# Causal mask of the scores: an add by VectorE in place of identity products on TensorE

## The chip, the cores and the metric

The kernel runs on one core of a Trainium2 chip. The metric is the device time of one execution, in microseconds (us); less is better. Rows from a trace come from one profiled execution of the kernel. The engines are called as the rows call them: PE (TensorE's matmuls), PEld (its weight loads), DVE (VectorE), ACT (ScalarE), POOL (GpSimd) and SP (SyncE).

## The reference

One step of a decoder layer for 1024 prompt tokens and 8 sample tokens. Every prompt token goes through six softmax heads with a forget gate ("fox") and six stick-breaking heads ("sb"), each 64 wide, and through a recurrent branch; a gated feed-forward part follows. Only the two attention functions bear on the change:

```python
def fox_attention(q, k, v, f_q, f_k, qpos, kpos):
    ...
        s = s + (jnp.swapaxes(fqb, 1, 2)[..., :, None] - fk_t[..., None, :])
        mask = kpos[None, :] <= qp[:, None]
        p = jax.nn.softmax(jnp.where(mask, s, -jnp.inf), axis=-1)
...
def stick_breaking_attention(q, k, v, qpos, kpos):
    ...
        z = jnp.einsum('bqhd,bkhd->bhqk', qb, k, preferred_element_type=jnp.float32) * scale
        mask = kpos[None, :] < qp[:, None]
        log_fail = jnp.where(mask, jax.nn.log_sigmoid(-z), 0.0)
```

## The kernel before

The work is written out by hand for each engine; semaphores tie the engines together, and every engine takes its instructions in the written order.

**Units.** The prompt's attention is cut into 72 units `u`, each for a pair of heads `t`, a block of 128 queries `qb` and a stretch `c` of at most 512 keys. Units 0 to 35 (`HALF_U` is 36) are the fox pairs, 36 to 71 the sb pairs. A pair has 12 units: one for each of `qb` 0 to 3, two for each of `qb` 4 to 7. The unit with `c == qb // 4` holds the block on the diagonal (`ends(u)`); there are 48 of these. Fox pairs take that stretch last of its two, sb pairs first.

**Steps.** All engines run a loop over steps `g`. In step `g` PE transposes the weights of unit `g - 3` (`turn`, L2409), computes the scores of unit `g` (`scores_of`, L2387 and for fox L2391), runs a slot of projection products (`dense`, L2326) where there is one, and multiplies unit `g - 4` with its values (`values`, L2427). Between these it runs small products for the 8 sample tokens and for the recurrence (`aux`; L2441, L2483, L2346 and L2476 among them), whose results leave one bank of PSUM before the next one may enter.

**Scores.** The scores of a unit lie in two of four banks (`score_bank(u)`), so that PE may write unit `g + 2` only when unit `g` has been read. For a diagonal unit PE adds the mask: per head one product of an identity in bf16 with a 128x128 mask of zeros and -1e30 (`ident_b`, `mk`; L2396). The semaphore `f_s` then tells that the unit's scores are there.

**Fox units.** DVE reads the scores (`take_scores`, L1098: negated copy to `pr`, with the row's least value), ACT takes exponentials (`exponentials`, L1947), DVE divides by the sum (`normalise`, L1106 and L1109, one step later), and PE's `turn` waits for that. With two stretches both units' turns wait for the second's `normalise`.

**Sb units.** ACT reads the scores twice (`odds`, L1959 and L1965: two sigmoids), DVE multiplies along the keys (`break_stick`, L1121 and L1125, one step later), and PE's `turn` waits for that.

**What else DVE does in a step:** `mix_low` (L1332), `split` of a projection weight into two parts (L984), `reduce` (L1029 and L1031, two passes over four pages of the sample tokens' key cache, some 3.4 us, in fox steps alone), the accumulation of `aux` products (L1249, L1251), and steps of the recurrence (`lru_step`, L1268 to L1313). ACT evicts the projections (L1806 to L1813) and the transposed weights (`take_turned`, L1940).

Of the kernel before, what the change touches and what calls it, by code (L numbers as in the profile page):

```python
# [8 lines left out]
BF16 = mybir.dt.bfloat16  # L9
# [3 lines left out]
P = 128  # L13


def hybrid_step(nc, i, o):
# [29 lines left out]
    with ExitStack() as ctx:  # L46
# [3 lines left out]
        def sem(name):  # L50
            return ctx.enter_context(nc.semaphore(name))
# [14 lines left out]
        ident = sb("ident", [P, P])  # L66
# [22 lines left out]
        def sbA(name, shape, dt=F32):  # L89
            return stA.enter_context(nc.sbuf_tensor(name, shape, dt))  # L90
# [3 lines left out]
        RWS = 4 + 2 * NB  # L94
        smp_rows = sbA("smp_rows", [RWS, W + 1])
        mk = sbA("mk", [P, 2, P], BF16)
        ident_b = sbA("ident_b", [P, P], BF16)
        bfg = sbA("bfg", [H, 1])
        lg_smp = sbA("lg_smp", [H, NB])
        f_min = sbA("f_min", [P, 4, 2, 2])  # L100
# [35 lines left out]
        qT = sbA("qT", [P, 2 * WT, SEQ])  # L136
        kT = sbA("kT", [P, 2, SEQ])
# [5 lines left out]
        f_rq = stF.enter_context(nc.sbuf_tensor("f_rq", [P, SEQ], F32R))  # L143
        f_rk = stF.enter_context(nc.sbuf_tensor("f_rk", [P, SEQ], F32R))
# [194 lines left out]
        u_pm = sem("u_pm")  # L339
        d_pm = sem("d_pm")  # L340
        d_ev = sem("d_ev")
        a_sn = sem("a_sn")
        v_c = sem("v_c")
        v_g = sem("v_g")
# [27 lines left out]
        f_s = sem("f_s")  # L372
# [35 lines left out]
        def tile_no(kind, x):  # L408
            return IN_TILES.index((kind, x))

        UNITS = [(t, qb, c) for t in range(NP2) for qb in range(TT)
                 for c in (range(qb // 4 + 1) if t < WT else reversed(range(qb // 4 + 1)))]
        NU = len(UNITS)
        UP = NU // NP2
        HALF_U = WT * UP
# [3 lines left out]
        def width(u):  # L419
            t, qb, c = UNITS[u]  # L420
            return min(512, (qb + 1) * P - 512 * c)

        def ends(u):
            t, qb, c = UNITS[u]
            return c == qb // 4

        def opens(u):
            return u == 0 or UNITS[u - 1][0:2] != UNITS[u][0:2]
# [4 lines left out]
        def step_of(u):  # L433
            return TT * UNITS[u][0] + UNITS[u][1]
# [18 lines left out]
        at = PRE  # L453
# [10 lines left out]
        for n in range(7, NIN):  # L464
            u = NCH * (n - 1) - 1
# [28 lines left out]
        for n in range(NSET):  # L494
            g = V_AT + n + n // NPG
            BEFORE[g], AFTER[g] = "fv%d" % n, "sv%d" % n
        for bg in range(2):
            g = V_AT + (NPG + 1) * bg + NPG
# [6 lines left out]
        at = PRE  # L505
# [29 lines left out]
        def score_bank(u):  # L535
            return ps[:, u % 2 * 2:u % 2 * 2 + 2]
# [122 lines left out]
        block = ctx.enter_context(nc.Block())  # L659
# [286 lines left out]
        def _(dve):  # L946
# [3 lines left out]
            nc.vector.scalar_tensor_tensor(out=c_rows, in0=c_rows, scalar=1.0, in1=c_half,  # L950
                                           op0=ALU.add, op1=ALU.mult).then_inc(s_csil, 1)
            dve.wait_ge(s_const, 2)
            nc.vector.tensor_copy(ident_b[:], ident[:])
            nc.vector.tensor_copy(mk[:], mask_f[:])
            nc.vector.memset(psB[:, 2], 0.0)
            nc.vector.memset(gate_w[:], 0.0).then_inc(s_gw0, 1)
# [17 lines left out]
            V = nc.vector  # L974
# [44 lines left out]
            for n in range(NRING):  # L1019
                last = V.memset(k_page[:, n, :, W:W + 1], 1.0)  # L1020
# [64 lines left out]
            V.tensor_copy(lg_out[:, 0:TT], ps_val[:, 0:TT * H].rearrange("p (t h) -> p t h", h=H))  # L1085
            V.tensor_copy(lg_out[0:NB, TT], ps_val[0:NB, TT * H:TT * H + H]).then_inc(s_fp, 1)

            def take_scores(u):

                t, qb, c = UNITS[u]  # L1090
                r, n = step_of(u) % 4, width(u)
                dve.wait_ge(f_s, u + 1)
                if pr_before(u) is not None:
                    dve.wait_ge(t_m, 2 * TURN["u", pr_before(u)] + 2)
                if c:
                    dve.wait_ge(f_m, u)
                for hd in range(2):
                    last = V.tensor_scalar(pr[:, halves(u)[hd], 0:n], score_bank(u)[:, hd, 0:n], -1.0, f_min[:, r, hd, 0:1] if c else None,  # L1098
                                           ALU.mult, ALU.min, accum_out=f_min[:, r, hd, c:c + 1])
                last.then_inc(f_m, 1)  # L1100
# [223 lines left out]
            def mix_low(n):  # L1324

                t, qb, c = UNITS[HALVES[n]]
                half = slice(qb // 4 * 512, qb // 4 * 512 + 512)
                dve.wait_ge(v_h, n + 1)
                dve.wait_ge(v_e, n + 1)
                last = n == len(HALVES) - 1  # L1330
                hi = acts_hi[:, t, half].bitcast(F32) if last else qT[:, t, half]
                V.tensor_tensor(acts_lo[:, t, half] if last else mix_lo[:], mix_lo[:].bitcast(F32), hi, ALU.subtract).then_inc(v_l, 1)  # L1332
# [12 lines left out]
            for g in range(NU + V_LAG):  # L1345
                decode_step(g)
                if g in LO_AT:
                    mix_low(LO_AT[g])
                if HALF_U < g <= NU:
                    break_stick(g - 1)  # L1350
                if g == HALF_U:
                    dve.wait_ge(f_s, HALF_U)
                    V.memset(stick[:, :, SEQ:SEQ + 1], 1.0).then_inc(s_fz, 1)
                if g < HALF_U:
                    take_scores(g)
                for n in SPLIT_AT.get(g, ()):
                    split(n)
                if 1 <= g <= HALF_U and ends(g - 1):
                    normalise(g - 1)
                if AFTER.get(g) == "level":  # L1360
                    take_level()
                for r in RED_AT.get(g, ()):
                    reduce(r)
                take_after(g)
                lru_step(g)
                if g == NU - 5:
                    dve.wait_ge(s_pm, DENSE_END)
                    for m in range(2):
                        g_split(m, m, 1)
                    V.tensor_copy(acts_hi[:, 0:2 * WT, SEQ:TOK], d_out[:]).then_inc(o_l, 1)  # L1370
                    dve.wait_ge(o_l, 1)
                    V.tensor_tensor(acts_lo[:, 0:2 * WT, SEQ:TOK], d_out[:], acts_hi[:, 0:2 * WT, SEQ:TOK].bitcast(F32), ALU.subtract).then_inc(o_l, 1)
# [356 lines left out]
        def _(act):  # L1729
# [9 lines left out]
            at = 0  # L1739
# [12 lines left out]
            for n in range(3):  # L1752
                r = min(P, NVD - n * P)
# [197 lines left out]
            def odds(u):  # L1951

                t, qb, c = UNITS[u]
                x, n = step_of(u) - WT * TT, width(u)
                nk = (qb + 1) * P
                act.wait_ge(f_s, u + 1)
                act.wait_ge(t_m, 2 * TURN["u", pr_before(u)] + 2)
                a, b = halves(u)
                A.activation(pr[:, a:b + 1, 0:n], score_bank(u)[:, :, 0:n], ACT.Sigmoid)  # L1959
                if opens(u) and x >= 2:  # L1960
                    act.wait_ge(b_w, max(v for v in range(u) if step_of(v) == step_of(u) - 2) - HALF_U + 1)
                elif x == 0:
                    act.wait_ge(s_fz, 2)
                at = SEQ - nk + 512 * c
                A.activation(stick[:, x % 2 * 2:x % 2 * 2 + 2, at:at + n], score_bank(u)[:, :, 0:n], ACT.Sigmoid, scale=-1.0).then_inc(b_z, 1)  # L1965
# [30 lines left out]
            for u in range(PRE):  # L1996
                evict(u)
                if u in ADA_AFTER:
                    n = ADA1 + ADA_AFTER[u]
# [76 lines left out]
            for c in range(1, NJ):  # L2076
                at = [AT[tt] for tt in TILES[c - 1]]
# [149 lines left out]
            for n, tt in enumerate(YORDER):  # L2227
                rows = P if tt < TT else NB
# [10 lines left out]
        def _(pe):  # L2239
            pe.wait_ge(s_ident, 1)  # L2240
            pe.wait_ge(s_csil, 2)
            for k in range(KT):
                last = nc.tensor.transpose(psT[:, 0, k * NC:(k + 1) * NC], c_rows[:, k * P:(k + 1) * P], ident[0:NC, 0:NC])
# [43 lines left out]
            at = 0  # L2287
# [3 lines left out]
            for n in range(3):  # L2291
                r = min(P, NVD - n * P)
                last = nc.tensor.transpose(psT[:, 0, n * P:n * P + r], vec_rows[0:r, 3 + n], ident[0:r, 0:r])
# [76 lines left out]
            def scores_of(u):  # L2370

                t, qb, c = UNITS[u]
                n, fox = width(u), t < WT
                if (qb, c) == (0, 0):
                    pe.wait_ge(s_pe, tile_done("k", t))
                    if fox:
                        pe.wait_ge(s_fl, 128 if t < 2 else 192)
                if 2 <= u < HALF_U + 2:
                    pe.wait_ge(f_m, u - 1)
                elif u >= 2:  # L2380
                    pe.wait_ge(b_z, u - HALF_U - 1)
                rows, keys = slice(qb * P, qb * P + P), slice(512 * c, 512 * c + n)
                bank = score_bank(u)
                diag = ends(u)
                for hd in range(2):
                    r = slice(HD * hd, HD * hd + HD)
                    last = nc.tensor.matmul(bank[:, hd, 0:n], qT[r, t, rows], kT[r, t % 2, keys], start=True, stop=not fox and not diag)  # L2387
                if fox:
                    for hd in range(2):
                        r = slice(64 * hd + 32 * (t % 2), 64 * hd + 32 * (t % 2) + 4)  # L2390
                        last = nc.tensor.matmul(bank[:, hd, 0:n], f_rq[r, rows], f_rk[r, keys], start=False, stop=not diag,  # L2391
                                                tile_position=(64 * hd + 32 * (t % 2), 0))
                if diag:
                    at = qb % 4 * P
                    for hd in range(2):
                        last = nc.tensor.matmul(bank[:, hd, at:at + P], ident_b[:], mk[:, 0 if fox else 1], start=False, stop=True)  # L2396
                last.then_inc(f_s, 1)

            def turn(u):
# [96 lines left out]
            for u in range(PRE):  # L2496
# [10 lines left out]
                if u in ADA_AFTER:  # L2507
                    n = ADA1 + ADA_AFTER[u]
# [385 lines left out]
```

## Time and profile before

| | |
|---|---|
| median of 3 runs | 1471.54 us (1470.44 to 1477.34) |
| the profiled execution: device time | 1471.51 us |
| its span, first to last instruction | 1469.9 us |
| the attention steps | about 149 to 625 us of the span |
| PE's busy time | 1416.4 us of the span (96%) |
| mean granted TensorE clock | 0.987 of full speed |

The span is what the rows show; the device time is 1.6 us longer. In a row, "x" is the number of instructions, and a bracket at its end holds the idle time of the engine before it, in us, and what ended it. PE's rows can overlap: a matmul starts before the one ahead of it has ended.

### The profile page before, as it was taken

Reading aid. Unit: us, or ns where it says so; the run is one execution under the profiler, and the core shown is the slowest. Engines: PE = TensorE matmul, PEld = TensorE weight load, DVE = VectorE, ACT = ScalarE, POOL = GpSimd, SP = SyncE. Lnnn points to the kernel's source line nnn. Section 1 sums busy time; section 2 is a strip of 40 time slices with the busy share of each in tenths; the row PEclk is TensorE's granted clock in tenths of the full one; section 3 lists DMA queues with packets and bytes.
Section 4 is the critical chain, followed back from the end, with each engine's and each line's share of the span. In section 5 each row is a group of like instructions: output and inputs, shape, how many; then the busy total and the mean of one; then the engine's idle time right before and its main releaser. Section 6 shows DMA issues by size and latency. Waiting matters only on the chain.

```text
span 1469.9 us, 28339 instructions
## 1 busy us (share of the span) xinstructions
PE 1416.4 (96%) x11044; PEld 1261.0 (86%) x11044; DVE 1000.8 (68%) x1715; ACT 528.3 (36%) x1001; POOL 183.2 (12%) x188
## 2 busy tenths in 40 slices
PE   5999999999999999899999999999999999999997
PEld 3878877676556787699999999999999999999996
DVE  3406798995565655864588777677767767667777
ACT  2212344454454574724452223131222313222233
POOL 0333000000000000002201212021111202111105
PEclk8999999899999999999999999999999999999998
DMA  9975855554873011541022111111121112112112
GB/s 339 303 242 153 256 179 180 185 182 152 272 224 112 23 52 37 194 130 45 30 73 65 44 50 38 51 58 30 58 65 52 44 44 58 30 58 65 52 33 115
DMA packets 167883, 160.64 MB, mean 109 GB/s; under 512 B 12428, under 2 KB 146420, under 8 KB 167745
## 3 DMA queue, kind: packets, MB, share of 16 engines
q1 hardware_dynamic: 135138, 141.15, 30.5%
q10 hardware_dynamic: 30566, 17.50, 4.1%
q8 instruction: 88, 1.44, 0.4%
q0 software_dynamic: 2048, 0.20, 0.2%
q14 instruction: 43, 0.34, 0.1%
HBM read 142.25 MB, written 13.79 MB: 106 GB/s over the span
## 4 chain that ended last, share of the span: by engine, by line
PE 77%; DVE 11%; issue 4%; ACT 3%; DMA 2%; SPq 2%; POOL 0%; DVEq 0%; ACTq 0%
PE ps L2682 26%; PE ps L2709 16%; PE ps L2326 12%; PE ps L2529 5%; PE ps L2723 3%; PE ps L2387 2%; DVE k_page L1029 2%; PE ps L2427 2%; PE ps L2409 2%; DVE pr L1098 1%; PE ps L2441 1%; PE ps L2249 1%; PE ps L2640 1%; DVE stick L1121 1%; PE ps L2812 1%
## 5 line engine op out<-in xcount | busy, mean ns | idle before, releaser
L2709 PE MATMUL ps<-g_buf,w_hi 128*128 128x258 f32 x1280 | 207.1, 284 | 0.0
L2326 PE MATMUL ps<-acts_hi,w_hi 128*128 128x344 f32 (+1 forms) x552 | 183.3, 332 | 1.9 <-DVE w_lo L984 0.9
L2709 PEld LDWEIGHTS ps<-g_buf,w_hi 128*128 128x128 f32 x1280 | 177.1, 190 | 1.1
L2326 PE MATMUL ps<-acts_hi,w_lo 128*128 128x344 f32 (+1 forms) x552 | 176.7, 320 | 0.0
L2326 PE MATMUL ps<-acts_lo,w_hi 128*128 128x344 f32 (+1 forms) x552 | 176.6, 320 | 0.0
L2124 ACT ACTIVATE w_hi<-w_raw 128x512 fp32r<-128x512 f32 x143 | 89.9, 629 | 240.7 <-PE ps L2709 192.3
L1614 DVE SCALAR_TENSOR_TENSOR resT<-ps,modT,resT 128x512 f32<-128x512 f32 x160 | 120.2, 751 | 74.2 <-PE ps L2709 73.3
L1524 DVE TENSOR_TENSOR w_lo<-w_raw,w_hi 128x512 fp32r<-128x512 f32 x143 | 114.8, 804 | 24.6 <-ACT w_hi L2124 24.4
L2709 PE MATMUL ps<-g_buf,w_lo 128*128 128x258 f32 x640 | 129.7, 284 | 0.0
L2682 PE MATMUL ps<-acts_hi,w_hi 128*128 128x258 f32 x608 | 123.1, 284 | 1.4 <-issue 1.4
L2682 PE MATMUL ps<-acts_hi,w_lo 128*128 128x258 f32 x608 | 122.9, 284 | 0.0
L2682 PE MATMUL ps<-acts_lo,w_hi 128*128 128x258 f32 x608 | 122.7, 283 | 0.0
L2326 PEld LDWEIGHTS ps<-acts_hi,w_hi 128*128 128x128 f32 (+1 forms) x552 | 101.8, 185 | 16.2 <-issue 13.4
L2326 PEld LDWEIGHTS ps<-acts_hi,w_lo 128*128 128x128 f32 (+1 forms) x552 | 101.8, 184 | 1.7
L2326 PEld LDWEIGHTS ps<-acts_lo,w_hi 128*128 128x128 f32 (+1 forms) x552 | 101.9, 185 | 1.5
L2709 PEld LDWEIGHTS ps<-g_buf,w_lo 128*128 128x128 f32 x640 | 98.9, 189 | 0.0
L2682 PEld LDWEIGHTS ps<-acts_hi,w_hi 128*128 128x128 f32 x608 | 94.6, 190 | 1.8 <-issue 1.6
L2682 PEld LDWEIGHTS ps<-acts_lo,w_hi 128*128 128x128 f32 x608 | 94.4, 190 | 0.0
L2682 PEld LDWEIGHTS ps<-acts_hi,w_lo 128*128 128x128 f32 x608 | 94.2, 189 | 0.0
L2682 PE MATMUL ps<-t_hi,w_hi 128*128 128x258 f32 x456 | 92.1, 283 | 0.9 <-DVE u_c L1569 0.9
L2682 PE MATMUL ps<-t_lo,w_hi 128*128 128x258 f32 x456 | 92.1, 284 | 0.0
L2682 PE MATMUL ps<-t_hi,w_lo 128*128 128x258 f32 x456 | 91.8, 282 | 0.0
(370 smaller groups left out, 2921.3 us busy)
## 6 DMA issues: line engine op xcount, KB each, us to landing
w_ada<-in_w_ada SPq DMA_DIRECT2D x12, 2048.0 KB, 9.3
w_raw<-in_w_up SPq DMA_DIRECT2D x44, 512.0 KB, 5.1
k_page<-in_cache_fox_k SPq DMA_DIRECT2D x64, 192.0 KB, 3.1
k_page<-in_cache_sb_k SPq DMA_DIRECT2D x64, 192.0 KB, 2.9
k_page<-in_cache_fox_v SPq DMA_DIRECT2D x64, 192.0 KB, 2.9
k_page<-in_cache_sb_v SPq DMA_DIRECT2D x64, 192.0 KB, 3.6
w_raw<-in_w_down SPq DMA_DIRECT2D x40, 256.0 KB, 2.8
w_raw<-in_w_in ACTq DMA_DIRECT2D x15, 512.0 KB, 5.3
```

The lines of the kernel that those rows point to most:

```text
L1029: V.tensor_tensor(pages, pages, row, ALU.mult).then_inc(s_km, 1)
L1524: V.tensor_tensor(wq_lo[:, at], raw_of(p, name), wq_hi[:, at].bitcast(F32), ALU.subtract).then_inc(w_s, 1)
L1614: V.scalar_tensor_tensor(out=res[:, 2 * h:2 * h + 2, 0:QP], in0=bank[:, :, 0:QP], scalar=modT[:, 5 * KT + m, 0:1], in1=res[:, 2 * h:2 * h ...
L2124: A.activation(wq_hi[:, Q[p, name] % 4], raw_of(p, name), ACT.Copy).then_inc(w_c, 1)
L2326: last = nc.tensor.matmul(bank[0:cols, 0:CH], w[:, n % 2, k, 0:cols], a[:, k, c * CH:(c + 1) * CH], start=k == 0 and w is w_hi and a is ac ...
L2387: last = nc.tensor.matmul(bank[:, hd, 0:n], qT[r, t, rows], kT[r, t % 2, keys], start=True, stop=not fox and not diag)
L2409: last = nc.tensor.transpose(psT[:, hd, b * P:b * P + P], pr[:, halves(u)[hd], b * P:b * P + P], ident[:])
L2427: last = nc.tensor.matmul(ps_val[r, qb % 4 * P:qb % 4 * P + P], tok[:, t % 2, kb, r], pt[:, u % 2, hd, b * P:b * P + P], start=opens(u) an ...
L2529: last = nc.tensor.matmul(out_bank(c, m)[:, 0:b - a], w, act[:, k, a:b], start=k == 0 and w is hi and act is acts_hi, stop=k == KT - 1 and ...
L2682: last = nc.tensor.matmul(bank[:, c], w[:, at, k], a[:, k, c * QC:(c + 1) * QC], start=opens_ and k == 0 and w is wq_hi and a is hi, stop= ...
L2709: last = nc.tensor.matmul(bank[:, c], w[:, k, cols], g_buf[:, k, n, at_:at_ + QC], start=k == 0 and w is hi and n == 0, stop=k == 1 and w ...
L2723: last = nc.tensor.matmul(bank[:, c], w[:, at, k], a[:, ks.start + k, (2 * h + c) * QC:(2 * h + c + 1) * QC], start=name[2] == "1" and k = ...
```

## The change

The identity products with the mask are gone from `scores_of`, and so is `ident_b`. DVE has a new function, `mask_scores`, which adds the mask to the diagonal 128 columns of both heads in PSUM, in one instruction that reads and writes the scores' own banks. A new semaphore, `m_s`, tells that it is done. For fox units it stands at the head of `take_scores`, which waits for it; for sb units it stands in the step's loop ahead of `break_stick`, and ACT's `odds` waits for it.

```diff
+            def mask_scores(u):
+
+                at = UNITS[u][1] % 4 * P
+                block, mask = score_bank(u)[:, :, at:at + P], mk[:, 0:1] if u < HALF_U else mk[:, 1:2]
+                dve.wait_ge(f_s, u + 1)
+                V.tensor_tensor(block, block, mask.to_broadcast([P, 2, P]), ALU.add).then_inc(m_s, 1)
+
             def take_scores(u):
...
+                if ends(u):
+                    mask_scores(u)
+                    dve.wait_ge(m_s, masked(u))
                 dve.wait_ge(f_s, u + 1)
...
+                if HALF_U <= g < NU and ends(g):
+                    mask_scores(g)
                 if HALF_U < g <= NU:
                     break_stick(g - 1)
...
-                act.wait_ge(f_s, u + 1)
+                act.wait_ge(m_s, masked(u)) if ends(u) else act.wait_ge(f_s, u + 1)
...
-                if diag:
-                    at = qb % 4 * P
-                    for hd in range(2):
-                        last = nc.tensor.matmul(bank[:, hd, at:at + P], ident_b[:], mk[:, 0 if fox else 1], start=False, stop=True)
                 last.then_inc(f_s, 1)
```

The order of the instructions shows where the new one stands. First DVE in fox step 13 (`ps` are the scores in PSUM, `[waits ...]` the semaphores that a row waits for), before:

```order
L1098 TENSOR_SCALAR pr,f_min<-ps 128x256 [waits t_m,f_s,d_d]
L1098 TENSOR_SCALAR pr,f_min<-ps 128x256
L1106 RECIPROCAL f_inv<-f_sum 128x2 [waits f_e]
L1109 TENSOR_SCALAR pr<-pr,f_inv 128x128 [waits f_r]
L1109 TENSOR_SCALAR pr<-pr,f_inv 128x128
```

and with the change (L1111 is the former L1098, L1119 and L1122 the former L1106 and L1109):

```order
L1096 TENSOR_TENSOR ps<-ps,mk 128x2x128 [waits f_s,d_d]
L1111 TENSOR_SCALAR pr,f_min<-ps 128x256 [waits t_m,f_s,m_s]
L1111 TENSOR_SCALAR pr,f_min<-ps 128x256
L1119 RECIPROCAL f_inv<-f_sum 128x2 [waits f_e]
L1122 TENSOR_SCALAR pr<-pr,f_inv 128x128 [waits f_r]
```

One instruction more stands ahead of the unit's own reading and of the division for the unit before. Second, DVE in sb steps 68 to 70, from step 68's `mix_low` on, before:

```order
L1332 TENSOR_TENSOR mix_lo<-mix_lo,qT 128x512 [waits v_e,v_h]
L1121 SCALAR_TENSOR_TENSOR stick<-stick,ones 128x513 [waits b_z]
...
L1304 SCALAR_TENSOR_TENSOR misc<-lru,misc 128x1032 [waits r_s]
...
L1308 TENSOR_TENSOR lru<-lru,misc 128x1032 [waits r_s]
L1309 SCALAR_TENSOR_TENSOR misc<-lru 128x1024 [waits r_d]
...
L1313 COPY lru_cols<-misc 128x9 [waits r_d]
L1121 SCALAR_TENSOR_TENSOR stick<-stick,ones 128x513 [waits b_z,r_d]
```

and with the change (L1345 is the former L1332, L1134 the former L1121, L1317 to L1326 the former L1304 to L1313):

```order
L1345 TENSOR_TENSOR mix_lo<-mix_lo,qT 128x512 [waits v_e,v_h]
L1096 TENSOR_TENSOR ps<-ps,mk 128x2x128 [waits f_s]
L1134 SCALAR_TENSOR_TENSOR stick<-stick,ones 128x513 [waits b_z]
...
L1317 SCALAR_TENSOR_TENSOR misc<-lru,misc 128x1032 [waits r_s]
...
L1321 TENSOR_TENSOR lru<-lru,misc 128x1032 [waits r_s]
L1322 SCALAR_TENSOR_TENSOR misc<-lru 128x1024 [waits r_d]
...
L1326 COPY lru_cols<-misc 128x9 [waits r_d]
L1096 TENSOR_TENSOR ps<-ps,mk 128x2x128 [waits f_s,r_d]
L1134 SCALAR_TENSOR_TENSOR stick<-stick,ones 128x513 [waits b_z]
```

The masks of units 68 and 70 come behind whatever DVE has to do first in those steps, and ACT's `odds` of the two units come behind the masks.

## Rows read from the trace of the kernel before

**Rows 1.** The page's first part: busy time of engines over the whole span.

```profile
PE 1416.4 (96%) x11044; PEld 1261.0 (86%) x11044; DVE 1000.8 (68%) x1715; ACT 528.3 (36%) x1001; POOL 183.2 (12%) x188
```

**Rows 2.** Busy time by stretches of the attention steps; the first line names the columns.

```profile
core 0: us, PE busy (x) PEld busy (x) DVE busy (x) ACT busy (x) POOL busy (x), PEclk, DMA share, GB/s
161.20:201.00 39.80, 39.18 (x265) 31.56 (x263) 38.55 (x67) 16.60 (x42) 0.00 (x0) 1.00 0.80 247
233.00:287.60 54.60, 50.22 (x354) 37.00 (x353) 53.52 (x93) 22.79 (x56) 0.00 (x0) 0.91 0.60 185
289.80:341.70 51.90, 50.81 (x381) 38.50 (x380) 48.20 (x93) 27.42 (x66) 0.00 (x0) 1.00 0.54 168
345.00:370.00 25.00, 24.91 (x196) 14.85 (x196) 11.04 (x27) 9.86 (x22) 0.00 (x0) 1.00 0.60 185
```

**Rows 3.** Line L2396, the mask products: ns min/median/max, first and last start.

```profile
L2396 PE MATMUL ps<-mk,ident_b x96: 219/229/314, 149.8 to 602.7; 128*128 128x128 bf16 x96
```

**Rows 4.** PE in order of time (start us, us): a mask pair and what follows.

```profile
194.91 0.29 PE L2396 MATMUL ps<-mk,ident_b 128*128 128x128 bf16 x2
195.00 0.41 PE L2326 MATMUL ps<-acts_hi,w_hi 128*128 128x344 f32 x1
...
594.37 0.28 PE L2396 MATMUL ps<-mk,ident_b 128*128 128x128 bf16 x2
594.59 0.44 PE L2427 MATMUL ps<-w_raw,tok 128*64 128x128 f32 x4
```

**Rows 5.** DVE in order of time: adds that read PSUM; two rows in dependence.

```profile
121.28 0.20 DVE L971 TENSOR_TENSOR modT<-ps,vecT 128x36 f32<-128x36 f32 x1 [4.16 <-PE ps L2255]
...
191.67 0.15 DVE L1106 RECIPROCAL f_inv<-f_sum 128x2 f32<-128x2 f32 x1
191.86 1.02 DVE L1109 TENSOR_SCALAR pr<-pr,f_inv 128x640 f32<-128x640 f32 x2
...
366.31 0.56 DVE L1251 TENSOR_TENSOR d_acc<-d_acc,ps 128x384 f32<-128x384 f32 x1 [2.98 <-PE ps L2441]
```

**Rows 6.** PE in order of time: five of its waits for DVE.

```profile
192.93 0.44 PE L2409 MATMUL ps<-ident,pr 128*128 128x128 f32 x2 [0.62 <-DVE pr L1109]
...
272.09 0.44 PE L2409 MATMUL ps<-ident,pr 128*128 128x128 f32 x2 [2.06 <-DVE pr L1109]
...
332.06 0.33 PE L2409 MATMUL ps<-ident,pr 128*128 128x128 f32 x1 [0.38 <-DVE pr L1109]
...
400.79 0.44 PE L2483 MATMUL ps<-ident,d_acc 128*128 128x128 f32 x2 [1.37 <-DVE d_acc L1251]
...
452.58 0.51 PE L2441 MATMUL ps<-k_page,scores 128*6 128x385 f32 x4 [2.05 <-DVE d_acc L1251]
```

**Rows 7.** Waits from 149 to 625 us: total us, times, longest us.

```profile
PEld ps L2441 <- DVE d_acc L1251: 5.8, 8, 2.3
```

**Rows 8.** Steps 61 and 68 to 72 in order of time: ACT, DVE, PE.

```profile
546.27 0.60 ACT L1959 ACTIVATE pr<-ps 128x512 f32<-128x512 f32 x1
...
594.69 0.81 ACT L1959 ACTIVATE pr<-ps 128x768 f32<-128x768 f32 x1
...
547.67 0.17 DVE L1313 COPY lru_cols<-lru 128x9 f32<-128x9 f32 x1
...
596.32 2.34 DVE L1121 TENSOR_TENSOR_SCAN stick<-stick,ones 128x513 f32<-128x513 f32 x2
...
606.69 1.23 DVE L1308 TENSOR_TENSOR lru<-lru,misc 128x1032 f32<-128x1032 f32 x1 [2.95 <-ACT lru L1904]
...
549.09 0.49 PE L2346 MATMUL ps<-ident,smpT 128*8 128x128 f32 x3
...
614.48 1.51 PE L2409 MATMUL ps<-ident,pr 128*128 128x128 f32 x8 [3.08 <-DVE pr L1125]
```

**Rows 9.** Two stretches in the columns of rows 2.

```profile
273.70:283.90 10.20, 10.17 (x48) 6.83 (x47) 9.96 (x22) 3.58 (x9) 0.00 (x0) 0.50 0.68 203
454.60:458.00 3.40, 3.40 (x22) 2.76 (x22) 3.26 (x6) 1.19 (x2) 0.00 (x0) 0.50 0.00 0
```

More of the change, by code:

```diff
@@ L96, in hybrid_step @@
         mk = sbA("mk", [P, 2, P], BF16)
-        ident_b = sbA("ident_b", [P, P], BF16)
         bfg = sbA("bfg", [H, 1])
@@ L341, in hybrid_step @@
         d_ev = sem("d_ev")
+        m_s = sem("m_s")
         a_sn = sem("a_sn")
@@ L425, in ends, with masked @@
             return c == qb // 4
+        def masked(u):
+            return sum(1 for v in range(u + 1) if ends(v))
         def opens(u):
@@ L952, in _ @@
             dve.wait_ge(s_const, 2)
-            nc.vector.tensor_copy(ident_b[:], ident[:])
             nc.vector.tensor_copy(mk[:], mask_f[:])
@@ L2383, in scores_of @@
                 bank = score_bank(u)
-                diag = ends(u)
                 for hd in range(2):
                     r = slice(HD * hd, HD * hd + HD)
-                    last = nc.tensor.matmul(bank[:, hd, 0:n], qT[r, t, rows], kT[r, t % 2, keys], start=True, stop=not fox and not diag)
+                    last = nc.tensor.matmul(bank[:, hd, 0:n], qT[r, t, rows], kT[r, t % 2, keys], start=True, stop=not fox)
                 if fox:
@@ L2390, in scores_of @@
                         r = slice(64 * hd + 32 * (t % 2), 64 * hd + 32 * (t % 2) + 4)
-                        last = nc.tensor.matmul(bank[:, hd, 0:n], f_rq[r, rows], f_rk[r, keys], start=False, stop=not diag,
+                        last = nc.tensor.matmul(bank[:, hd, 0:n], f_rq[r, rows], f_rk[r, keys], start=False, stop=True,
                                                 tile_position=(64 * hd + 32 * (t % 2), 0))
-                if diag:
-                    at = qb % 4 * P
-                    for hd in range(2):
-                        last = nc.tensor.matmul(bank[:, hd, at:at + P], ident_b[:], mk[:, 0 if fox else 1], start=False, stop=True)
                 last.then_inc(f_s, 1)
```

## The prediction, made before the changed kernel ran

> **What bounds the kernel now.** I read four views in this order. First the page's busy shares [rows 1]: PE 96%, DVE 68%. Taken over the whole span they say that work should leave PE for DVE. That average mixes stages, so next the busy time by stretches of the attention steps [rows 2]. The reader is to see three stretches of fox steps in which DVE is the full engine: 38.55 of 39.80 us, 53.52 of 54.60, 48.20 of 51.90. PE has idle time in the second (50.22 of 54.60). In the fourth, from 345 us, it is the other way round: PE 24.91 of 25.00, DVE 11.04. So attention alternates between two bounds, and a mask is worth something else in each. Third, PE's waits [rows 6]: each DVE-bound stretch ends in a wait of PE for a division (L1109) or, later, for an accumulation of `aux` products (L1251; eight such waits of L2441 sum to 5.8 us [rows 7]). What DVE gets on top ahead of such a wait, PE pays in full. Last, the order of time in the sb steps 61 and 68 to 72 [rows 8], where ACT's and DVE's recurrence work stands around the new adds.
>
> **What PE gets back.** The 96 products show 229 ns each [rows 3], 22 us in all. But matmuls overlap; what counts is how much later the next one starts. A pair ahead of `dense` takes 195.00 - 194.91 = 0.09 us, a pair ahead of `values` 594.59 - 594.37 = 0.22 us [rows 4]. Of the 48 pairs, 32 have `dense` or a transpose behind them and 16 have `values`: 32 x 0.10 + 16 x 0.22 = 6.7 us. This is the most that can come back, a third of the busy time. It comes back only where PE itself sets the pace. By the units' steps these are the fox units 7, 9, 11, 19, 29, 31, 33 (0.3 + 0.2 + 0.65 us with the mixed successors), the sb units 36 to 38 and four from 40 to 46 (0.8), and those from 49 to 66 without 56, 60 and 61 (1.15): **about 3.1 us**. The rest only lengthens waits for DVE.
>
> **What DVE pays for one mask.** No row of before adds into PSUM in place. The nearest are two adds that read PSUM: 0.20 us for 36 columns and 0.56 for 384 [rows 5], so 1.03 ns a column and about 0.16 fixed: 256 columns take 0.42 us. In fox units the instruction behind must wait for it; the row of such a pair is L1106 and L1109, where the second starts 191.86 - 191.67 = 0.19 us after the first of 0.15, so 0.04 more. **p = 0.46 us.** Bounds: 0.36 if the add overlaps its neighbours, as the successive instructions there mostly do, and 0.75 if writing back to PSUM costs a further pass of some 0.3 us. I take the middle, being an interpolation between two rows of nearly the same form. The Trainium skill's "VectorE: DVE Perf Modes", section "The DRAIN you can't avoid", says that a semaphore between two instructions costs nothing extra; these rows show 0.04 us. By the page 48 masks would be cheaper by some 2 us on DVE, which changes no sign here.
>
> **Where those masks lie ahead of a wait of PE** (unit numbers; diagonal units run 0 to 3, 5, 7, 9, 11 in each dozen of a fox pair):
> - up to 192.93: units 2, 3 and 5, 3p. Those of 0 and 1 lie in DVE's waits for its first pages.
> - 233 to 272: units 13, 14, 15, 17, 4p.
> - 290 to 332: units 21, 23 to 27, 6p, less 0.2 as the scores come sooner.
> - three single ones ahead of later waits (373, 400.79 and 460 us): units 35, 39, 48, 3p less 0.2.
>
> Together 16p - 0.4 = **7.0 us**. The other masks go into DVE's idle time: in 345 to 370 us it has 14 of 25 us free [rows 2].
>
> **Sb masks that hold ACT.** `odds` used to wait for PE alone and now waits for DVE's queue too. In most steps DVE is free and `odds` comes 0.2 to 0.9 us later, with several us of room before `turn` (three steps behind). Two places have no room [rows 8]:
> - Step 61: DVE ends `lru_step` at 547.84 (547.67 + 0.17), mask to 548.3, so `odds` moves from 546.27 to about 548.34. ACT's eviction behind it moves with it, and PE's L2346 (549.09) waits for that: **0.8 us**.
> - Steps 68 to 70: DVE is free for unit 68's mask only at 596.32, so `odds` moves from 594.69 to 596.8, by 2.1. ACT has no gap until its L1904, for which DVE's L1308 at 606.69 waits (2.95 us); this slides by 2.1 too. Unit 70's mask stands behind that `lru_step` and adds 0.46 ahead of `break_stick`, for which PE's `turn` at 614.48 already waits 3.08 us: **2.5 us**.
>
> Here the new wait is the cost, not the add: queued behind ACT's waiting `odds` are evictions and the recurrence's activations. The removed cast of `ident_b` at the kernel's start gives nothing, since PE and the first loads are later than DVE there. After step 72 nothing changes.
>
> **The clock.** After the 2.06 us wait at 272.09 PE's granted clock is 0.50 of full from 273.7 to 283.9, that is 1.2 in place of 2.4 GHz; after the 2.05 us wait at 452.58 it is 0.50 from 454.6 to 458.0 [rows 6, 9]. After the 0.62 us wait at 192.93 it stays 1.00 [rows 2]. The change makes longer waits: 0.62 + 1.4 = 2.0 at 192.93, 0.38 + 2.6, up to 2.9, at 332.06, and 1.37 + 0.46 = 1.8 at 400.79. I count two new falls of the shorter kind. PE is 3.40 of 3.40 us busy in that one, so half of it, 1.7 us, is lost: **3.4 us** for two. In the longer one DVE is full (9.96 of 10.20), and the clock costs nothing there.
>
> **The sum.** 7.0 + 0.8 + 2.5 - 3.1 = +7.2 us, with the clock +10.6. The profiled execution took 1471.51 us, as good as the median of the runs (1471.54): 1471.5 + 10.6 = **1482 us**. Its own range, with p from 0.40 to 0.55 and one to three falls, is 1478 to 1487. About half a per cent (7.4 us) is what a measurement of this kernel can tell from no change, so slower begins at 1478.9.
>
> **Rivals.**
> - *No new fall of the clock*: the waits grow, the clock holds. For it: waits of DVE-bound stretches may be split over several small ones, such as the transposes ahead of 332.06. 1471.5 + 7.2 = 1478.7, within the bound. 22%.
> - *The add in PSUM costs double*: p = 0.75. For it: no row shows such a write. Against: the two adds that read PSUM go at 1 ns a column, so nothing there points to a second pass. 16 x 0.3 = 4.8 more and another fall: 1489. 12%.
> - *The delay is swallowed*: waits of PE at these places may have further causes that end just as late (L1251 waits, the pages' DMA in the first stretches), so that half of the 16p and one sb place are lost: 1471.5 + 3.5 + 0.8 - 3.1, or up to 1474.5. 10%.
> - *PE is the bound throughout*: every mask is hidden by DVE's free third, all 6.7 us come back: 1464.8 us, not slower than before. For it stand the whole-span shares [rows 1]; it decides where DVE's stretches keep more than 0.46 us of slack per mask. Against it: rows 2, where DVE has 1.1 us free of 54.6. 6%. The Trainium skill's "Perfetto Trace Analysis", section "Identifying the Most-Contended Engine", has the engine with the highest occupancy optimised first, which would be PE; the same page warns that matmul busy time is a bad measure, and under "Optimization Strategy" that a kernel can have several regimes. The stretches here agree with the warnings.
>
> The forecast itself keeps 50%. Slower by over 0.5%: 0.45 of the forecast's 0.50, the double price's 0.12 and 0.07 of the rival at the bound, together 0.64. Same: 0.05 and 0.15 of these two, 0.10 of the swallowed delay and half of the last, 0.33. Faster: the other half, 0.03. The range for 8 in 10, from the swallowed delay to the double price, is 1474 to 1489 us.
>
> **What would show it.** L2396 is gone and a DVE line has 48 instructions of about 0.42 us: this tells p. PE's waits for DVE near 193, 272, 332 and 400 us are longer by 1.4, 1.8, 2.6 and 0.5. Two stretches more at a granted clock of 0.50 follow them. `odds` of units 61 and 68 start 2 us later against their scores, and PE's `turn` near the end of attention waits over 5 us in place of 3.08. Past attention everything is shifted by one constant. The prediction is wrong if the adds take 0.7 us, if PE's waits for L1109 grow by much less than p for each mask, or if PE's fall of clock is absent or lands where PE has most to do.

## The result and the profile after

| | before | with the change |
|---|---|---|
| median of 4 runs | 1473.45 us (1470.44 to 1477.34) | 1488.62 us (1488.15 to 1490.79) |
| ratio, 95% interval | | 1.0088 (1.0059 to 1.0116) |
| profiled execution, span | 1469.9 us | 1489.2 us |
| mean granted TensorE clock | 0.987 | 0.979 |

The change makes the kernel slower by 0.88%, about 13 us (9 to 17). The prediction was 1482 us within 1474 to 1489. The ratio on record is not the quotient of the two medians, which is 1.0103 (15.2 us). In later sessions the kernel before ran from 1468 to 1484 us, so kernels are compared by ratios to runs of before on the same chip, not by single times.

The page's first part and the new line, for [rows 1, 3]:

```profile
PE 1425.9 (96%) x10948; PEld 1268.1 (85%) x10948; DVE 1018.6 (68%) x1762; ACT 528.9 (36%) x1001; POOL 184.0 (12%) x188
L1096 DVE TENSOR_TENSOR ps<-ps,mk x48: 423/432/433, 156.1 to 631.9; 128x256 f32<-128x256 f32 x48
```

An add that reads and writes PSUM takes 0.43 us. The shares on the page hardly move: PE 96%, DVE 68%, as before. Whoever reads only these sees nothing. PE has 96 instructions fewer and is still busy 9.5 us longer; its granted clock is lower.

PE in order of time with the change: one wait that lies elsewhere now, and three that answer to waits of [rows 6], the second of them at the end of the fox stretches.

```profile
176.63 0.65 PE L2341 MATMUL ps<-acts_hi,w_hi 128*128 128x344 f32 x1 [1.66 <-DVE w_lo L987]
...
282.75 0.69 PE L2419 MATMUL ps<-ident,pr 128*128 128x128 f32 x2 [2.06 <-DVE pr L1122]
...
347.44 0.77 PE L2419 MATMUL ps<-ident,pr 128*128 128x128 f32 x5 [0.41 <-DVE pr L1122]
...
416.88 0.55 PE L2493 MATMUL ps<-ident,d_acc 128*128 128x128 f32 x3 [1.92 <-DVE d_acc L1264]
```

The row at 282.75 answers to 272.09 of before, 347.44 to 332.06, 416.88 to 400.79. PE is 10.7, 15.4 and 16.1 us late at these rows, yet the waits are 2.06, 0.41 and 1.92 us, before 2.06, 0.38 and 1.37. **A wait need not be longer where the delay is large**: PE itself was late, partly from waits further ahead and partly from half clock, so it met DVE's delay instead of waiting for it. How late the instruction is against its twin tells the delay; the length of its wait does not.

The busy times of the fox stretch between PE's waits for the divisions of units 11 and 27: of before (235.57 is the wait ahead of rows 6's 272.09), and of the change.

```profile
235.57:332.06 96.49, 92.06 (x664) 68.12 (x664) 92.67 (x161) 46.36 (x114) 0.00 (x0) 0.95 0.59 183
```

```profile
244.34:347.44 103.10, 94.65 (x639) 69.75 (x639) 97.53 (x172) 46.69 (x114) 0.00 (x0) 0.90 0.56 170
```

The third pair of numbers is DVE. The stretch grew by 6.61 us: DVE is busy 4.86 us longer (eleven masks, 11 x 0.43 = 4.7) and idle 5.57 us in place of 3.82. The idle time that came on top is at two masks which wait for PE's scores:

```profile
301.37 0.43 DVE L1096 TENSOR_TENSOR ps<-ps,mk 128x256 f32<-128x256 f32 x1 [2.60 <-PE ps L2405]
...
313.29 0.43 DVE L1096 TENSOR_TENSOR ps<-ps,mk 128x256 f32<-128x256 f32 x1
313.76 0.75 DVE L1111 TENSOR_SCALAR_CACHE_REDUCE pr<-ps,f_min 128x512 f32<-128x512 f32 x1
...
337.56 0.43 DVE L1096 TENSOR_TENSOR ps<-ps,mk 128x256 f32<-128x256 f32 x1 [0.88 <-PE ps L2405]
```

At the first DVE had waited 2.11 us in the trace of before, ended by the mask product; at the second not at all:

```profile
289.76 0.62 DVE L1098 TENSOR_SCALAR_CACHE_REDUCE pr<-ps,f_min 128x384 f32<-128x384 f32 x1 [2.11 <-PE ps L2396]
```

Both waits of the change come 5 to 8 us behind stretches in which PE had half its clock:

```profile
282.30:295.90 13.60, 13.15 (x57) 9.11 (x58) 13.32 (x26) 4.55 (x10) 0.00 (x0) 0.50 0.73 229
323.20:330.10 6.90, 6.90 (x34) 4.22 (x32) 6.73 (x13) 3.82 (x12) 0.00 (x0) 0.51 0.78 247
```

The first of these answers to the 10.20 us of before [rows 9]; the second is new. Another new fall, 3.4 us from 418.8 on, stands behind the wait at 416.88. In all PE had half clock for 48 us between the first scores and the end of attention, before for 20 us.

ACT and PE in order of time at the two sb places of [rows 8]:

```profile
566.74 0.60 ACT L1974 ACTIVATE pr<-ps 128x512 f32<-128x512 f32 x1 [2.08 <-DVE ps L1096]
615.68 0.81 ACT L1974 ACTIVATE pr<-ps 128x768 f32<-128x768 f32 x1 [2.09 <-DVE ps L1096]
```

```profile
568.23 0.49 PE L2361 MATMUL ps<-ident,smpT 128*8 128x128 f32 x3 [0.66 <-ACT lru L1821]
620.93 0.88 PE L2419 MATMUL ps<-ident,pr 128*128 128x128 f32 x3 [4.55 <-ACT w_raw L1955]
```

ACT waits for the mask by name, and PE then for ACT: 0.66 us where it had none, and 4.55 us in place of 2.25 at the transposes of unit 67, whose row before was:

```profile
599.95 1.06 PE L2409 MATMUL ps<-ident,pr 128*128 128x128 f32 x8 [2.25 <-DVE pr L1125]
```

The wait of 4.55 us is for the eviction of an earlier unit's transposes, which stood in ACT's queue behind the waiting `odds`.

**How late PE is, by stretches.** Each PE instruction of before has its twin in the other trace. The table tells by how many us the twin falls further behind within a stretch (times of before's trace; one profiled execution for each kernel, so an entry also holds that execution's own clock). The kernels are those of the experiments below.

| kernel | ahead of 149 | 149-233 | 233-342 | 342-390 | 390-410 | 410-530 | 530-560 | 560-640 | 149-640 |
|---|---|---|---|---|---|---|---|---|---|
| the change | 6.2 | 2.5 | 7.0 | 0.1 | 1.9 | 0.8 | 0.6 | 2.2 | 14.9 |
| fox_dve | 0.9 | 0.5 | 6.3 | 0.6 | 0.0 | 1.2 | 0.0 | 0.0 | 8.6 |
| sb_dve | 0.4 | 1.0 | 0.2 | 0.1 | 1.7 | -0.5 | 0.6 | 2.5 | 5.7 |
| no_mask | 4.0 | 0.3 | -0.1 | -1.0 | 0.0 | 0.5 | -0.1 | -0.2 | -0.7 |
| both | 3.1 | 0.6 | 7.6 | 2.1 | 0.3 | 0.3 | 0.8 | 2.3 | 14.1 |
| three_on_pe | 5.0 | 1.8 | 6.9 | 1.9 | 0.3 | -0.5 | -0.1 | -0.6 | 9.7 |
| hybrid | 8.2 | 0.8 | 1.8 | -0.3 | 0.0 | -0.8 | -0.1 | 0.4 | 1.8 |
| rest | 4.1 | 2.6 | 6.7 | 0.3 | 0.3 | 0.4 | 0.7 | 2.0 | 12.9 |
| spare_add | 3.3 | -0.1 | 5.1 | 0.7 | 0.0 | 1.2 | 0.0 | -0.5 | 6.3 |
| after_fill | 8.1 | 1.2 | 8.3 | 0.0 | 2.7 | 1.1 | 0.6 | 2.8 | 16.7 |
| before_fill | 4.0 | 0.8 | 1.3 | 0.0 | 0.1 | 0.2 | 0.0 | 0.4 | 2.8 |

The first column is not the change's doing: ahead of any mask, kernels whose start is that of before are 0.4 to 8.2 us behind too. Nearly all of it arises in the first 50 us. Of the change's 6 us, half comes from 33 us on, where PE has half clock (36.5 to 46.8 us of its own time). The other 3 us come from 20 to 25 us, and the granted clock does not show them: it reads 1.00 there, yet the sixteen products of L2255 (now L2270) that took 1.88 us before (from 21.39 us) take 3.48 (from 21.80). Why they do is not shown.

Behind 640 us the change gets 1.9 us back, 1.6 of them where before had a fall near 1448 us that is not in its trace.

### The profile page after: what moved, and what is told of

It is laid out like the page before. It is cut to its first block, busy times and chain, and to the rows that moved or that the text cites. A ratio compares the mean times of both kernels' runs of the same rounds, so it can differ in the third digit from the quotient of the medians.

```text
span 1489.2 us, 28212 instructions
## 1 busy us (share of the span) xinstructions
PE 1425.9 (96%) x10948; PEld 1268.1 (85%) x10948; DVE 1018.6 (68%) x1762; ACT 528.9 (36%) x1001; POOL 184.0 (12%) x188
## 4 chain that ended last, share of the span: by engine, by line
PE 79%; DVE 10%; issue 4%; ACT 3%; DMA 2%; SPq 2%; ACTq 0%; POOL 0%; DVEq 0%
PE ps L2692 26%; PE ps L2719 16%; PE ps L2341 12%; PE ps L2539 5%; PE ps L2733 3%; PE ps L2401 3%; PE ps L2437 2%; PE ps L2419 2%; DVE k_page L1032 1%; PE ps L2451 1%; PE ps L2264 1%; DVE pr L1111 1%; PE ps L2650 1%; DMA w_ada<-in_w_ada 1%; PE ps L2822 1%
```

## The experiments

**One kind of heads at a time.** Products and adds are chosen by unit. The cut is against the change, and the identity products of before are put back with it (for `sb_dve` the condition is `u >= HALF_U`):

```diff
+        def by_dve(u):
+            return ends(u) and (u < HALF_U)
...
-                if ends(u):
+                if by_dve(u):
                     mask_scores(u)
...
+                diag = ends(u) and not by_dve(u)
...
+                if diag:
+                    at = qb % 4 * P
+                    for hd in range(2):
+                        last = nc.tensor.matmul(bank[:, hd, at:at + P], ident_b[:], mk[:, 0 if fox else 1], start=False, stop=True)
```

> The mask by DVE for the 24 diagonal fox units alone; sb units keep the products on PE. Theory (DVE's queue): in the profile after, PE fell behind by some 10 us between 149 and 373 us of before's time, where DVE is full; this kernel has all of that and nothing of the sb part: about 1481 us (1478 to 1484), with falls of the granted clock after the same waits as in the profile after. Rival 1 (what counts is ACT's new wait in sb units): within 3 us of before. Rival 2 (the 6 us that PE lost ahead of 45 us belong to the change, and not to that one execution): the profile shows them here only if the start is the cause, and the start is here as before, so about 1475 to 1478 would be left.

Measured: 1.0053 (1.0030 to 1.0076), 7.8 us; 8.6 us of delay in attention, 6.3 of it from 233 to 342 us. The theory's place is right, its size a little high; the fall of the clock near 177 us did not come. Rival 1 falls, since the interval begins above 3 us. Rival 2 is answered by the table's first column: 0.9 us here, so the 6 us belonged to one execution.

> The mask by DVE for the 24 diagonal sb units alone; fox units keep the products on PE. Theory: single masks ahead of the waits near 401 and 460 us (0.5 us), step 61 (0.8 us), steps 68 to 70 (2.5 us), one or two more falls of the clock (1.7 us each), less 1.9 us that PE gets back: about 1475 us (1473 to 1478). Rival 1 (ACT's wait decides): 1480 us and more, most of the loss. Rival 2 (sb masks hidden): 1469.5 us.

Measured: 1.0026 (1.0000 to 1.0051), 3.8 us; 5.7 us of delay in attention, at the places named: 390 to 410, 530 to 560 and 560 to 640 us. Both rivals' times lie just beyond the ends of the interval (1480 us would be 1.0058, 1469.5 us 0.9986); the places speak against them more clearly than the time. The two parts add up to 1.0079, the whole is 1.0088.

**PE's saving and DVE's cost, each alone.** `no_mask` is the kernel before with

```diff
-                diag = ends(u)
+                diag = False
```

and `both` is the change with the products of before put back (`diag = ends(u)`).

> Neither the products on PE nor the adds on DVE: the mask is left out, so that this is the saving of PE by itself. Theory: PE gets back only what lies in stretches in which it sets the pace, about 3 us: 1468.5 us (1467 to 1470), and all PE waits for DVE grow by the rest. Rival 1 (PE is the bound throughout): 6.7 us, 1464.8 us. Rival 2: PE's longer waits bring more falls of its clock, and these take the 3 us back: 1471.5 us or more.

Measured: 0.9982 (0.9960 to 1.0004), 2.7 us less, in the profiled attention 0.7 us less. The 96 products give back about 3 us by the median of the runs; 6.7 us (0.9955) lies just beyond the interval, but no saving at all (1.0000), the edge of rival 2, lies within it.

> The products on PE are kept and DVE adds the mask as well, with the same waits as in the change (the mask counts twice, which leaves the weights at zero): the cost on DVE by itself. Theory: the changed kernel's time plus what PE gets back there, some 3 us, about 1490 us, the same waits of PE, shorter by 0.1 to 0.2 us for each mask. Rival (the clock falls because PE has less to do): fewer falls than with the change, 1480 to 1484 us.

Measured: 1.0100 (1.0062 to 1.0137), 14.8 us, with PE's products all there; 14.1 us of delay in attention, at the change's places but for one: 342 to 390 us has 2.1 here in place of 390 to 410 us. PE had half clock for 31 us of attention in place of the change's 48. So there was less of it, as the rival said, but the time did not fall to 1480 to 1484 us. The loss is DVE's side of the change. 1.0100 and 0.9982 make 1.0082, against 1.0088.

**Is it DVE's time, or the bank?** The kernel before, with one add from SBUF to SBUF in each diagonal fox unit:

```diff
+        spare = sbA("spare", [P, 2, P])
...
+                if ends(u):
+                    V.tensor_tensor(spare[:], ident[:].unsqueeze(1).to_broadcast([P, 2, P]), mk[:, 0:1].to_broadcast([P, 2, P]), ALU.add)
```

> The kernel before, masks on PE, and in each of the 24 diagonal fox units DVE makes one spare add of 128x256 from SBUF to SBUF at the place where the change has its mask; nothing waits for it and no bank is written. Theory (in fox units DVE's time is the cost, whatever the add does): as the fox-only kernel without what PE gets back there, 1.005 to 1.008, 8 to 11 us more in 149 to 640 us. Rival (the cost is the wait for the scores' bank and its write): under 1.003.

Measured: 1.0055 (1.0029 to 1.0081), the same as `fox_dve`, 5.1 us from 233 to 342 us. The spare add's line:

```profile
L1095 DVE TENSOR_TENSOR spare<-ident,mk x24: 413/426/428, 153.4 to 378.4; 128x256 f32<-128x256 f32 x24
```

It takes 0.43 us like the one in PSUM, nothing waits for it, and the loss is there. The reading of the scores behind it starts 0.34 us after it:

```profile
295.83 0.43 DVE L1095 TENSOR_TENSOR spare<-ident,mk 128x256 f32<-128x256 f32 x1 [3.34 <-PE ps L2399]
296.17 0.61 DVE L1101 TENSOR_SCALAR_CACHE_REDUCE pr<-ps,f_min 128x384 f32<-128x384 f32 x1
```

Behind a mask, for which the reading waits, it is 0.47 us (313.29 to 313.76 above). Over the eleven masks from 233 to 342 us the 0.13 makes 1.4 us, about what this kernel has less than `fox_dve` there (5.1 against 6.3, one execution each). In fox units the cost is DVE's time, some three quarters of it the add and the rest the wait for the add; it needs no write to the scores' bank. The rival's 1.003 lies at the very end of the interval, so the place of the loss says more against it than the time. Of the 8 to 11 us expected from 149 to 640 us, 6.3 came; the ratio is within what was stated.

**Three masks back to PE**, `by_dve(u)` being `ends(u) and u not in (61, 68, 70)`.

> The change, but the masks of units 61, 68 and 70 stay products on PE. Theory (at these three the wait of ACT for DVE's queue costs 0.8 and 2.5 us): 3.3 us less than the change, 1485 us; in the profile PE's wait near 621 us is back from 4.55 to about 2.3 us. Rival (something later was due anyway, as the recurrence that ACT and DVE still have to do): the wait goes to the next transposes and at most 1 us is won.

Measured: 1.0060 (1.0039 to 1.0082), 0.28% or 4.1 us less than the change; the intervals of the two overlap. The places are clear: 530 to 560 us falls from 0.6 to -0.1, 560 to 640 us from 2.2 to -0.6, together 3.5 us, and PE's wait is back:

```profile
615.19 0.52 PE L2429 MATMUL ps<-ident,pr 128*128 128x128 f32 x3 [2.25 <-DVE pr L1143]
```

**The clock.** PE makes spare transposes ahead of its long waits, to have work in them; `n` and the places are by step or unit:

```diff
+            def fill(n):
+                turn_free(turned[0], 0)
+                for _ in range(n):
+                    nc.tensor.transpose(psT[:, 0, 0:P], ident[:], ident[:])
...
+                if g in FILL_BEFORE:
+                    fill(FILL_BEFORE[g])
                 if g in BEFORE:
                     aux(BEFORE[g])
```

> The change as it is, and PE makes 4 to 8 spare transposes of the identity into a bank that the next transpose overwrites, ahead of eight of its long waits between 176 and 470 us (0.22 us each, 0.9 to 1.8 us, each less than the wait). The work that counts is the same. Theory (a part of the loss is the granted clock, which fell after the waits at 177, 283, 322, 417 and 470 us in the profile after): these falls go, and with them some 6 us: 149 to 640 us of before's time cost 9 us more than before in place of 15, about 1482 us. Rival 1 (falls lie where DVE is the bound and cost nothing): as the change, 1488 us. Rival 2 (the spare work delays PE): above 1490 us.

Measured: 1.0088 (1.0064 to 1.0112), as the change. Half clock in attention went from 48 to 27 us, and no time came of it. Each spare transpose took 0.11 us at full clock, half of what was expected, so the fillers cover about half of the time that was meant. And PE now waited at other places:

```profile
292.60 0.46 PE L2341 MATMUL ps<-acts_hi,w_hi 128*128 128x344 f32 x1 [2.63 <-DVE d_small L1214]
...
418.92 0.79 PE L2374 MATMUL ps<-ident 128*128 128x128 f32 x3 [2.05 <-ACT w_raw L1955]
```

The second waits for the bank that the filler itself writes; the first is a wait for DVE that the change does not have. So the test is not clean. It speaks for rival 1, and against 6 us that could be had back by such work; what the half-clock time is worth it can't say.

> The kernel before with the same spare transposes ahead of its own longest waits (near 236, 269, 272, 373, 401 and 452 us). Theory: the half clock of 273.7 to 283.9 and of 454.6 to 458.0 goes; the first is hidden by DVE, the second gives 1.7 us: 1 to 3 us under before. Rival (the clock does not depend on that): the same falls at the same places, 0 to 1 us more than before.

Measured: 0.9991 (0.9971 to 1.0010), inconclusive: the theory's 1 to 3 us less and the rival's 0 to 1 us more both lie within the interval. The fall near 454.6 was gone in the profile, the one at 273.7 was shorter and later.

**Only the masks where PE sets the pace**, and the complement; `by_dve(u)` for `hybrid` is `u in (7, 9, 11, 29, 31, 33)` or an sb unit other than 39, 40, 48, 56, 60, 61, 68, 70, and `rest` has the others.

> Only the masks that lie where PE sets the pace go to DVE: fox units 7, 9, 11, 29, 31, 33 and the sb units without 39, 40, 48, 56, 60, 61, 68 and 70; all others stay on PE. Theory: PE gets back 22 pairs of 0.1 to 0.22 us, some 2.8 us, and nothing is lost: 2 to 3 us under before. Rival (PE's waits later take it back, or the clock falls after them): within 1 us of before.

Measured: 0.9967 (0.9945 to 0.9990), 4.9 us less than before (1.5 to 8.1): the one kernel here that beats both. Its profile doesn't show this: the profiled execution was the slowest of its twelve (1482 us), 8.2 us behind ahead of 149, and in attention 1.8 us longer than before, not shorter. By the account given here 22 pairs can give back no more than all 48 do in `no_mask` (2.7 us). So the size of the gain is not settled, and where it arises is not shown.

> The complement of the mixed kernel: DVE adds the masks that lie ahead of a wait of PE for DVE (fox units 0 to 3, 5, 12 to 15, 17, 19, 21, 23 to 27, 35; sb units 39, 40, 48, 56, 60, 61, 68, 70), PE keeps the other 22 pairs. Theory (the whole loss lies in these, and the other 22 are a gain): the ratios of the two kernels add up, 1.0088 + 0.0033, so 1.010 to 1.014, worse than the change with fewer masks moved. Rival (every mask on DVE costs something): 26 of 48 masks give half to three quarters of the loss, 1.005 to 1.007.

Measured: 1.0076 (1.0047 to 1.0105), between the two, and 12.9 us of delay in attention against the change's 14.9. So these 26 masks carry most of the loss, 2.6 + 6.7 us of it in the first two stretches. The ratios of `hybrid` and `rest` make 1.0043 together, against 1.0088: they do not add up as the theory had it, though the intervals are wide. That the other 22 are a gain rests on `hybrid` alone.

## Why the prediction held, and where it did not

**The bound that changes by stretch** was right, and it is what decides. The Trainium skill's "Perfetto Trace Analysis", section "Optimization Strategy", says that kernels can have several regimes; the traces agree, with 6.3 to 8.3 us lost from 233 to 342 us wherever all fox masks there are DVE's, and 1.8 us or less where DVE has neither these nor a spare add. Occupancy of the whole span, by which PE should have been relieved, pointed the wrong way.

**p = 0.46 us** was right: 0.43 for the add, and 0.04 from its end (313.29 + 0.43) to the start of the instruction that waits for it (313.76). Writing back to PSUM costs no second pass: SBUF alone takes 0.43 as well. Without a wait for the add it would be 0.34, near the lower bound of 0.36.

**16p - 0.4 = 7.0 us of single masks** was too little. From 233 to 342 us it had 10p - 0.2 = 4.4 us; 7.0 came. A mask itself is as costed: from the wait at 235.57 to that at 272.09 PE fell behind by 1.89 us, where 4p = 1.8. From there to 332.06 it was 4.72 us, where 6p - 0.2 = 2.6. Two things were not in the sum and make 1.9 of these 2.1 us: unit 19's mask (0.5 us), which I had put to a stretch of PE's, and DVE waiting for PE, 0.5 + 0.9 us more at the masks of units 21 and 27, whose scores came late behind half clock.

The prediction held that half clock costs nothing where DVE is full. That step failed: it costs when DVE comes to wait for the scores that PE makes meanwhile. The kernels bear this out. Ahead of unit 21's scores DVE waits 2.11 us in before and 1.92 in `no_mask`, each with 10.2 us of half clock behind PE's wait near 272, and 3.57 us in `hybrid` with 13.7 us; `hybrid` has no fox mask there and still lost 1.8 us. In `before_fill` the fall is shorter, but later (284.7 to 291.6), and DVE waits 3.39 us; 1.3 us are lost. In the change it is 2.60 us behind 13.6 us of half clock, with DVE itself later by its masks. Ahead of unit 27's scores DVE waits 0.9 us in the three kernels that have a fall between 315 and 330 us (the change, `fox_dve`, `rest`) and not at all in the others.

From 149 to 233 us the net term was 3p less some 0.3, about 1.1; the change and `rest` lost 2.5 and 2.6, `three_on_pe` 1.8, `fox_dve` and `both` 0.5 and 0.6. The first two had a wait of PE for `split` with half clock behind it (1.66 us at 176.63, in `rest` 1.52), `three_on_pe` a shorter one (1.04) at full clock, the last two none. What tells these executions apart was not tried.

**The sb places**, 0.8 and 2.5 us, came as forecast: 0.6 and 2.2, and they go when the three masks go. `odds` of units 61 and 68 waited 2.08 and 2.09 us for the mask, as forecast. One detail was wrong: the second shows at the transposes of unit 67 and not of 69, since ACT's eviction stood behind the waiting `odds`.

**PE's saving of 3.1 us** fits `no_mask` (2.7 us) and `hybrid` (4.9), with wide intervals; that of `no_mask` does not exclude that nothing comes back. The rival with PE as the bound throughout is gone.

**The clock, two falls of 1.7 us**: there were more than two: PE's half clock in attention grew by 27 us (from 20.5 to 47.8), where two falls are 6.8. One can be priced. The wait for the accumulation of unit 39's step is the same in two kernels:

```profile
402.82 0.52 PE L2503 MATMUL ps<-ident,d_acc 128*128 128x128 f32 x2 [1.91 <-DVE d_acc L1269]
...
403.00:406.40 3.40, 3.40 (x15) 2.85 (x15) 3.06 (x6) 0.84 (x3) 0.00 (x0) 0.51 0.83 272
```

```profile
416.69 0.55 PE L2503 MATMUL ps<-ident,d_acc 128*128 128x128 f32 x3 [1.91 <-DVE d_acc L1269]
...
416.70:420.10 3.40, 3.33 (x22) 3.01 (x23) 3.25 (x6) 1.02 (x4) 0.00 (x0) 1.00 0.90 281
```

First `sb_dve`: clock 0.51 behind it, and 390 to 410 us costs 1.7 us. Then `three_on_pe`: clock 1.00, and it costs 0.3. One fall of 3.4 us is worth 1.4 us there, close to the 1.7 of the sum. The others agree: the change, with the fall, has 1.9; `rest`, with a wait of 1.92 us and no fall, and `both`, with 1.69 and no fall, have 0.3. From 410 to 530 us it is clock as well: the change, `fox_dve`, `spare_add` and `no_mask`, the last without any add, have 6.8 us of half clock there and 0.5 to 1.2 us of delay (before has 3.4); `sb_dve`, `three_on_pe`, `both` and `rest`, with 3.4 us, have -0.5 to 0.4.

**The signs that it named** were in part badly chosen. PE's waits were to grow by 1.4, 1.8, 2.6 and 0.5 us near 193, 272, 332 and 400 us. Near 193 the wait shrank from 0.62 to 0.25 us, at the next two it stayed, and only the last grew, by 0.55. By its own words (waits for L1109 that grow by much less than p for each mask) the prediction would have counted as wrong here. The delay was there all the same, 1.89 us up to 272.09; it shows in how late PE is, not in that wait.

The sum of 10.6 us stands against 13 us (9 to 17) timed and 14.9 in the profiled attention. The largest part that it lacks lies in the fox stretches, 2.6 us from 233 to 342 us and 1.4 ahead of that. Its own narrow range, p from 0.40 to 0.55 and one to three falls, comes to about 1479 to 1485 us from its terms, not 1478 to 1487.

## What to carry to other kernels

Read which engine is full in each stretch, and move work off an engine only in the stretches that it bounds: all 48 masks moved lose 0.88%, while the 22 that lie where PE sets the pace gain 0.33% (0.10 to 0.55). A queue that now has a wait in it delays what stands behind the waiting instruction: three masks of 0.43 us each made 3.5 us through ACT (by the profiles; 4.1 by the times). Measure a delay by how late an instruction is against its twin, since a wait can stay the same while both sides are late.

## What the runs showed of the hardware that was not expected

The same wait of PE, 1.91 us at the same instruction, was followed by half clock in one execution and by full clock in another. In the first 50 us executions of programs with the same start differ by up to 7.5 us in how late PE is, and the granted clock explains only a part: in the change's trace sixteen products took 3.48 us in place of 1.88 where it reads 1.00. An add of 128x256 in float32 takes 0.43 us on DVE whether it works in PSUM in place or from SBUF to SBUF; the instruction behind it starts 0.47 us after it if it waits for the add, and 0.34 if it does not.
